# A forgetting-attention mixer: norms and running sums between the panels of the values' projection

## What was changed

The values' projection, the squares, the head sums, the running sums and the head scaling become one stage, `FoxValues`. TensorE's order in it is: panels 0 and 1; the running sums and the head sums; panel 2; the running sums spread over partitions; panel 3; the head scaling. The transposes and the logarithms of the forget gates move behind queries and keys. In the forget projection and in every projection to tokens, VectorE copies the results out before it splits the last panel. The spatial gate uses four banks, not two in turn.

```diff
@@ class ProjectTokens @@
     def vector(self, dve):
         c = self.c
-        for j in range(4):
+        for j in range(3):
             c.ahead(c.split_low, dve, self.panel0, j, 0, 4)
+        self.results(dve)
+        c.ahead(c.split_low, dve, self.panel0, 3, 0, 4)
@@ class SpatialGate @@
+    BANKS = 4, 6, 7, 5
...
         for g in range(4):
-            after(pe, self.made, g - 1)
+            if self.BANKS[g] == 5:
+                pe.wait_ge(self.zed.sem, NT)
             for i in range(NT):
-                mm = pe.matmul(c.psum[:, 6 + g % 2, i * P:(i + 1) * P], self.v[:, i, g * P:(g + 1) * P],
+                mm = pe.matmul(c.psum[:, self.BANKS[g], i * P:(i + 1) * P], self.v[:, i, g * P:(g + 1) * P],
@@ class LogForget @@
     def vector(self, dve):
...
-        c.ahead(c.split_low, dve, self.panel0, 0, 0, 1)
-        dve.wait_ge(self.loads.done.sem, self.loads.value())
         dve.wait_ge(c.panels_used.sem, self.panel0 + 1)
         dve.tensor_copy(c.up[0:FOX, 0, :], c.psum[0:FOX, bank, :]).then_inc(c.banks_freed.sem, 1)
+        dve.wait_ge(c.banks_freed.sem, self.product0 + 1)
+        dve.sem_inc(c.banks_freed.sem, 3)
+        c.ahead(c.split_low, dve, self.panel0, 0, 0, 1)
...
+class ForgetLogs(Stage):
+    def __init__(self, lf):
+        self.lf = lf
+    def tensor(self, pe):
+        self.lf.turn(pe)
+    def scalar(self, act):
+        self.lf.logs(act)
+    def vector(self, dve):
+        self.lf.forget(dve)
...
+class FoxValues(ProjectTokens):
...
+    def tensor(self, pe):
+        after(pe, self.c.banks_freed, self.product0)
+        self.panel(pe, 0)
+        self.panel(pe, 1)
+        pe.wait_ge(self.gated.made.sem, 4)
+        self.forget_sums.along(pe)
+        self.head_sums.tensor(pe)
+        self.panel(pe, 2)
+        self.forget_sums.spread(pe)
+        self.panel(pe, 3)
+        self.head_scale.tensor(pe)
+
+    def scalar(self, act):
+        c = self.c
+        self.head_sums.square_all(act)
+        for j in range(2):
+            c.ahead(c.split_high, act, self.panel0, j, 0, 4)
+        self.forget_sums.keep(act)
+        self.head_sums.scalar(act)
+        c.ahead(c.split_high, act, self.panel0, 2, 0, 4)
+        self.forget_sums.copies(act)
+        c.ahead(c.split_high, act, self.panel0, 3, 0, 4)
+        self.head_scale.scalar(act)
+
+    def vector(self, dve):
+        c = self.c
+        for j in range(2):
+            c.ahead(c.split_low, dve, self.panel0, j, 0, 4)
+        self.head_sums.vector(dve)
+        c.ahead(c.split_low, dve, self.panel0, 2, 0, 4)
+        self.results(dve)
+        c.ahead(c.split_low, dve, self.panel0, 3, 0, 4)
+        self.head_scale.vector(dve)
@@ plan @@
     qkp = add(Project(c, "e_w_qk", 8, (c.xh, c.xl), start, norm, qk))
+    add(ForgetLogs(lf))
     add(spatial)
...
-    add(HeadSquares(qk_sums))
-    vvp = add(ProjectTokens(c, "e_w_vv", (c.xh, c.xl), start, vv, norm=norm))
-    add(qk_sums)
-    add(ForgetSums(c, lf))
-    hn = add(HeadScale(c, qk_sums, [lf.gq[:] if t < 4 else c.col("e_gk") for t in range(8)]))
+    hn = HeadScale(c, qk_sums, [lf.gq[:] if t < 4 else c.col("e_gk") for t in range(8)])
+    vvp = add(FoxValues(c, "e_w_vv", start, vv, norm, spatial, qk_sums, ForgetSums(c, lf), hn))
```

More of the change, by code:

```diff
@@ L1076, in tensor, with panel @@
     def tensor(self, pe):
+        after(pe, self.c.banks_freed, self.product0)
+        for j in range(4):
+            self.panel(pe, j)
+    def panel(self, pe, j):
         c = self.c
         ah, al = self.parts
-        after(pe, c.banks_freed, self.product0)
-        for j in range(4):
[L1081 to L1092, removed]
+        n = self.panel0 + j
+        slot = n % SLOTS
+        pe.wait_ge(c.weights_split.sem, n + 1)
+        for b in range(2):
+            k = 2 * j + b
+            pe.wait_ge(self.source.ready.sem, self.source.ready0 + k + 1)
+            for i in range(self.tiles):
+                t = slice(i * P, (i + 1) * P)
+                w = slice(b * 512, (b + 1) * 512)
+                mm = three(c.nc, c.psum[:, (self.product0 + i) % RING_BANKS, :], ah[:, k, t], al[:, k, t],
+                           c.wh[:, slot, w], c.wl[:, slot, w], k == 0, k == KD - 1)
+        mm.then_inc(c.panels_used.sem, 1)
     def scalar(self, act):
@@ L1104, in vector, with results @@
         c = self.c
-        for j in range(4):
+        for j in range(3):
             c.ahead(c.split_low, dve, self.panel0, j, 0, 4)
+        self.results(dve)
+        c.ahead(c.split_low, dve, self.panel0, 3, 0, 4)
+    def results(self, dve):
+        c = self.c
         dve.wait_ge(c.panels_used.sem, self.panel0 + 4)
@@ L2303, in __init__ @@
         self.masked, self.mixed, self.made, self.high, self.ready = [c.flag(n) for n in names]
+        self.zed = c.flag("lf_z")
         self.chain = c.flag("vector_chain")
@@ L2327, in vector @@
                 ch.link(dve.tensor_tensor(t.rearrange("p (i n) -> p i n", i=NT),
-                                          c.psum[:, 6 + g % 2, :].rearrange("p (i n) -> p i n", i=NT),
+                                          c.psum[:, self.BANKS[g], :].rearrange("p (i n) -> p i n", i=NT),
                                           self.bias[:, g:g + 1, :].to_broadcast([P, NT, P]), ALU.add))
@@ L2375, in tensor, with turn @@
         mm.then_inc(c.panels_used.sem, 1)
+    def turn(self, pe):
+        c = self.c
         pe.wait_ge(c.banks_freed.sem, self.product0 + 1)
@@ L2382, in scalar, with logs @@
     def scalar(self, act):
+        self.c.ahead(self.c.split_high, act, self.panel0, 0, 0, 1)
+    def logs(self, act):
         c = self.c
-        c.ahead(c.split_high, act, self.panel0, 0, 0, 1)
         act.wait_ge(self.zed.sem, NT)
@@ L2393, in vector, with forget @@
         c = self.c
-        ch = Chain(dve, self.chain)
         bank = self.product0 % RING_BANKS
-        c.ahead(c.split_low, dve, self.panel0, 0, 0, 1)
-        dve.wait_ge(self.loads.done.sem, self.loads.value())
         dve.wait_ge(c.panels_used.sem, self.panel0 + 1)
         dve.tensor_copy(c.up[0:FOX, 0, :], c.psum[0:FOX, bank, :]).then_inc(c.banks_freed.sem, 1)
+        dve.wait_ge(c.banks_freed.sem, self.product0 + 1)
+        dve.sem_inc(c.banks_freed.sem, 3)
+        c.ahead(c.split_low, dve, self.panel0, 0, 0, 1)
+    def forget(self, dve):
+        c = self.c
+        ch = Chain(dve, self.chain)
+        dve.wait_ge(self.loads.done.sem, self.loads.value())
         dve.wait_ge(self.turned.sem, 1)
@@ L2405, in vector @@
         dve.wait_ge(self.zed.sem, NT)
-        dve.wait_ge(c.banks_freed.sem, self.product0 + 1)
-        dve.sem_inc(c.banks_freed.sem, 3)
         ch.link(dve.tensor_scalar(self.gq[:], c.col("e_gq"), 1.0 / 8, None, ALU.mult))
@@ L2413, in vector, with along @@
         dve.tensor_tensor(self.z[3], self.z[2], self.z[1], ALU.subtract).then_inc(self.lf.sem, 1)
-class ForgetSums(Stage):
+class ForgetLogs(Stage):
[7 more added lines that the diff above has]
+        self.lf.forget(dve)
+class ForgetSums:
     def __init__(self, c, lf):
         self.c, self.lf = c, lf
-    def tensor(self, pe):
+    def along(self, pe):
         c, s = self.c, self.lf
@@ L2430, in tensor, with spread @@
         mm.then_inc(s.summed.sem, 1)
+    def spread(self, pe):
+        c, s = self.c, self.lf
         pe.wait_ge(s.kept.sem, 1)
@@ L2437, in tensor, with keep @@
             mm.then_inc(s.summed.sem, 1)
-    def scalar(self, act):
+    def keep(self, act):
         c, s = self.c, self.lf
@@ L2443, in scalar, with copies @@
             s.kept.sem, 1)
+    def copies(self, act):
+        c, s = self.c, self.lf
         s.free(act)
@@ L2447, in scalar, with __init__ @@
             act.activation(s.sums[:, h, :], c.psum[:, 4 + h % 2, :], ACT.Copy).then_inc(s.kept.sem, 1)
+class FoxValues(ProjectTokens):
+    def __init__(self, c, weights, source, dest, norm, gated, head_sums, forget_sums, head_scale):
+        super().__init__(c, weights, (c.xh, c.xl), source, dest, norm=norm)
+        self.gated = gated
+        self.head_sums, self.forget_sums, self.head_scale = head_sums, forget_sums, head_scale
+    def tensor(self, pe):
+        after(pe, self.c.banks_freed, self.product0)
+        self.panel(pe, 0)
[8 more added lines that the diff above has]
+    def scalar(self, act):
+        c = self.c
+        self.head_sums.square_all(act)
[8 more added lines that the diff above has]
+    def vector(self, dve):
+        c = self.c
+        for j in range(2):
[5 more added lines that the diff above has]
+        self.head_scale.vector(dve)
 class PoolMeans(Stage):
```

## The program it belongs to

```python
def even_mixer(h, w_in, b_f, g_v, w_s, b_s, g_qn, g_kn, w_out):
    z = h @ w_in
    uv = jax.nn.gelu(z[..., :2 * A_WIDTH])
    u, v = uv[..., :A_WIDTH], uv[..., A_WIDTH:]
    ...                                            # q, k, vv: 8 heads of 64, cut from z
    f_logit = z[..., o + 3 * FOX_WIDTH:].astype(jnp.float32) + b_f.astype(jnp.float32)
    log_f = jax.nn.log_sigmoid(f_logit)
    q = rms_norm(q, g_qn)
    k = rms_norm(k, g_kn)
    y_a = chunk_gmlp(u, v, g_v, w_s, b_s)          # u * (W_s rms_norm(v) + b_s)
    y_b = forgetting_attention(q, k, vv, log_f).astype(h.dtype)
    return jnp.concatenate([y_a, y_b], axis=-1) @ w_out
```

## The kernel as it stood

| what | value |
|---|---|
| time, median of 3 runs | 2720.51 us (2719.8 to 2720.86) |
| the profiled execution's own time | 2722.52 us |
| its span | 2720.7 us |
| TensorE (PE) busy | 2603.9 us, 96% |
| VectorE (DVE) busy | 1430.1 us, 53% |
| ScalarE (ACT) busy | 946.1 us, 35% |
| mean granted TensorE clock | 0.98 |

### Its profile

How to read it: one execution, slowest core, us unless ns; L and a number is a source line. 1 busy time by engine, 2 the same in 40 slices (tenths; PEclk the granted TensorE clock), 3 DMA queues, 4 the chain that set the end, 5 groups by cost and what they waited for, 6 DMA issues and landing times.

```text
span 2720.7 us, 34006 instructions
## 1 busy us (share of the span) xinstructions
PE 2603.9 (96%) x12132; PEld 2122.1 (78%) x12132; DVE 1430.1 (53%) x2139; ACT 946.1 (35%) x1659; POOL 372.8 (14%) x313
## 2 busy tenths in 40 slices
PE   6988999999999999999998898999999999999999
PEld 5866888877777788888777786788878877688887
DVE  5896444435787544443443565544434656544422
ACT  5454332223466323222333434332222124333221
POOL 2003000011166400012100040200011050300000
PEclk9999999999999999999998998999999998999999
DMA  4202333223200232322321022233323332133322
GB/s 147 78 1 62 94 99 93 81 97 128 82 1 1 63 100 93 98 79 93 115 72 32 16 95 60 80 98 95 92 86 107 95 95 93 55 100 93 96 97 70
DMA packets 61149, 219.82 MB, mean 81 GB/s; under 512 B 7152, under 2 KB 7408, under 8 KB 60672
## 3 DMA queue, kind: packets, MB, share of 16 engines
q1 hardware_dynamic: 58896, 209.15, 24.8%
q0 software_dynamic: 2160, 9.44, 1.0%
HBM read 216.47 MB, written 2.10 MB: 80 GB/s over the span
## 4 chain that ended last, share of the span: by engine, by line
PE 84%; DVE 10%; ACT 3%; issue 1%; POOL 1%; ACTq 0%; DMA 0%; DVEq 0%; SPq 0%; POOLq 0%
PE psum L212 24%; PE psum L214 24%; PE psum L213 24%; DVE conv_out L847 3%; DVE wl L195 2%; PE psum L1904 2%; PE psum L1881 1%; ACT wh L189 1%; PE psum L1210 1%; PE psum L1158 1%; DVE x L743 1%; PE psum L2713 1%; PE psum L2109 1%; PE psum L1864 1%; PE psum L1863 1%
## 5 line engine op out<-in xcount | busy, mean ns | idle before, releaser
L212 PE MATMUL psum<-xh,wh 128*128 128x512 f32 x1880 | 739.0, 393 | 32.1 <-DVE wl L195 23.5
L213 PE MATMUL psum<-xl,wh 128*128 128x512 f32 x1880 | 735.2, 391 | 0.0
L214 PE MATMUL psum<-xh,wl 128*128 128x512 f32 x1880 | 735.0, 391 | 0.0
L189 ACT ACTIVATE wh<-raw 128x1024 fp32r<-128x1024 f32 x404 | 421.6, 1057 | 783.3 <-PE psum L214 777.1
L195 DVE TENSOR_TENSOR wl<-raw,wh 128x1024 fp32r<-128x1024 f32 x404 | 551.7, 1378 | 145.6 <-ACT wh L189 143.0
L212 PEld LDWEIGHTS psum<-xh,wh 128*128 128x128 f32 x1880 | 354.4, 189 | 108.0 <-issue 24.0
L214 PEld LDWEIGHTS psum<-xh,wl 128*128 128x128 f32 x1880 | 354.1, 188 | 75.9 <-issue 0.8
L213 PEld LDWEIGHTS psum<-xl,wh 128*128 128x128 f32 x1880 | 354.6, 189 | 74.5 <-issue 0.6
L212 PE MATMUL psum<-hidden_high,wh 128*128 128x512 f32 x704 | 276.5, 393 | 4.3 <-DVE wl L195 3.8
L213 PE MATMUL psum<-hidden_low,wh 128*128 128x512 f32 x704 | 274.2, 390 | 0.0
L214 PE MATMUL psum<-hidden_high,wl 128*128 128x512 f32 x704 | 274.0, 389 | 0.0
(11 more groups left out here) (381 smaller groups left out, 3288.6 us busy)
## 6 DMA issues: line engine op xcount, KB each, us to landing
raw<-ffn_in SPq DMA_DIRECT2D x176, 512.0 KB, 3.5
raw<-ffn_out SPq DMA_DIRECT2D x64, 448.0 KB, 4.2
raw<-ffn_out SPq DMA_DIRECT2D x32, 512.0 KB, 3.6
raw<-pw SPq DMA_DIRECT2D x24, 512.0 KB, 3.5
raw<-o_w_hgg SPq DMA_DIRECT2D x12, 512.0 KB, 4.2
raw<-w_q SPq DMA_DIRECT2D x8, 512.0 KB, 3.6
raw<-w_o SPq DMA_DIRECT2D x8, 512.0 KB, 3.5
raw<-e_w_qk SPq DMA_DIRECT2D x8, 512.0 KB, 3.5
```

Source lines behind the costliest of these rows:

```text
L189: self.nc.scalar.activation(self.wh[:, slot, :], self.raw[:, slot, :], ACT.Copy).then_inc(self.weights_high.sem, 1)
L212: nc.tensor.matmul(out, ah, bh, start=start, stop=False)
L213: nc.tensor.matmul(out, ah, bl, start=False, stop=False)
L214: return nc.tensor.matmul(out, al, bh, start=False, stop=stop)
```

## Expected

TensorE was taken as the bound, through late handovers and a lowered clock. About 9.5 us around the forget projection and 1 us in the second place sum to 10.5 us, so 2710 us; predicted 2710.5 us, range 2705 to 2717.

## Measured

New time over old: 0.9963, so close to no change.

The time fell from 2720.69 us to 2710.05 us (medians of 6 runs each); the ratio is 0.9963, with a 95% interval of 0.9954 to 0.9973, so 10.1 us less, 7 to 13 by the interval (one minus the ratio, times the time before; the savings of the experiments are worked out in the same way).

The account below looks back on a forecast made before the run.

Parts of the forecast that it names:

- The two waits around the forget projection: Before and after the forget projection: copies put first shrink each TensorE wait to about 0.85 us, 4.6 us gained.
- The clock behind these waits: After both forget-projection waits: with short waits the clock holds, so matmuls avoid 0.43 us instead of 0.23 us; 4.4 us.
- The values' stage and the gate: Values' projection, what follows it and the spatial gate: gains and losses together put at 1 us gained.
- Four banks: In the spatial gate: four banks save about 1.5 us.
- The rest of the values' stage: Values' stage: narrow matmuls only change places, nothing won; at the end something is lost before the head scaling.
- Panel 2 of the values: Values' stage: panel 2 pays for the clock lowered by narrow matmuls, instead of the spread matmuls; nothing won.
- VectorE's value copies and split: End of the values' stage: four copies (2.72 us) and a panel split now stand before the head scaling, a loss.
- The way in which it could have become slower: Values' stage: half clock through panels 2 and 3, spread and head scaling; about 2730 us; chance of slower 0.04.
- The early copies: Around the forget projection: copies first shorten two waits, 4.6 us, and hold the clock, another 4.4 us.
- the moved transposes: At the forget projection: four transposes moved away, 0.5 us gained.
- the second place: The values' projection and what follows, with the spatial gate's four banks: 1 us gained in all.

## Looking back

### Why the prediction was right in its sum, and which step was off

The kernel became 10.1 us faster (7 to 13) because three waits of TensorE are cut: two around the forget projection, from 3.22 and 3.05 us to 0.94 and 0.77 us, as VectorE now copies results out before it splits a weight panel, and one of 1.95 us in the spatial gate, which is gone with four banks instead of two. With these two edits alone, on the kernel before, it took 2712.38 us, ratio 0.9966 (0.9952 to 0.9979), beside 2710.05 us and 0.9963 for the whole change. The interleaving of sums and panels, the larger part of the diff, adds nothing that could be measured (the intervals leave room for a few us): with the sums behind the values again, and the rest of the change kept, it took 2712.17 us, ratio 0.9964.

**The two waits around the forget projection, put at 4.6 us: right.** They went from 3.22 to 0.94 us and from 3.05 to 0.77 us, together 4.6 us. With the copies moved alone the time fell by 4.4 us (1.9 to 6.8). Before, the copy that TensorE waited for stood in VectorE's queue behind a split that waits for ScalarE, though nobody needed the split's result for several panels: the copies of v, whose data were ready at 1355.5 us, began at 1357.80 us, as the split of 1356.66 us (1.23 us long) ended; in the changed kernel they began as the matmuls ended. The Trainium skill says of ScalarE and VectorE ("TensorE: Matmul & The Clock Gate", section "Architectural detail: the array is 16× 32×32, not 1× 128×128"): "ACT/DVE are strict FIFO". The trace agrees: the second copy, whose data were ready at 1365.6 us, began at 1367.94 us, behind a split of 1366.80 us.

**The clock behind these waits, "worth another 4.4 us": the step that was mis-sized.** The mechanism is there: with the waits kept but filled with matmuls whose results nobody reads, the clock stayed at 1.00 through them in the trace of that kernel. But the size was taken from one execution, and even that one holds 3.9 us: its forget projection took 6.93 us and its queries and keys 46.39 us, against 5.7 and 43.7 us at full clock. A second profile of the same kernel has the same two waits and took 5.70 and 44.99 us: 1.3 us lost. The changed kernel with VectorE's old order put back has them too, and lost 1.6 us (5.70 and 45.27 us). That is a mean of 2.3 us, an estimate from three traces. In the time, the filled waits gave 0.8 us, and at most 3.3 us by the interval. Behind the first wait the clock fell in one of the three traces, behind the second in all three: a wait of 3.22 us at the same place left it at 0.51 in the first profile and at 1.00 in the second. The Trainium skill says that the window in which the gate looks at TensorE is "free-running" and "doesn't reset when your kernel starts" ("TensorE: Matmul & The Clock Gate", section "What's actually happening"). The two profiles agree with that; no run here tests it.

**The values' stage and the gate, put at 1 us: too small, which hid the miss in the sum.** Four banks were forecast to save 1.5 us. In the traces the gate went from 6.13 to 3.93 us with the transposes added to it, and to 3.49 us without them: 2.6 us. Beyond that the gate's own wait of 1.95 us can cost clock too: in the second profile of before, the clock was at 0.50 for 3.4 us behind it, and it also fell there in the kernel with the copies moved alone. Adding the four banks to that kernel took its ratio from 0.9984 to 0.9966, about 5 us; in the traces the gate's part went from 6.95 to 3.49 us and the values' stage from 57.81 to 57.12 us, both with a clock loss in the first of the two figures.

**The rest of the values' stage: as forecast, near nothing.** Panel 2 of the values did pay for the narrow matmuls of the head sums and running sums ahead of it (0.43 us a matmul for its first 3.6 us), and the matmuls that spread the running sums were quicker for it (7.43 us instead of 9.79 us). VectorE's value copies and split did come into the chain, for 3.9 us, and the clock did not fall in that wait (1.00 over the 11.4 us). In sum 57.2 us became 56.9 us. The way in which it could have become slower, a clock that stays at half through panels 2 and 3, did not come: it was back at 1.00 from 1441.3 us.

**The sum.** That the total came out so near the forecast is luck: two misses cancelled. The early copies were to bring 9.0 us (4.6 and 4.4) and brought 4.4 us alone; all the rest was to bring 1.5 us (the moved transposes and the 1 us of the second place) and brought about 5.7 us, with some 2.5 and 3.5 us of uncertainty either way. In the traces the shorter waits and the values' stage make 7.6 us (2.3, 2.8 with the moved transposes, 2.2 and 0.3). The measured 10.1 us leave 2.5 us, within the interval, for clock that no longer falls behind any of the three places. In the traces with the old waits it cost a mean of 2.3 us around the forget projection (three traces) and of 0.8 us behind the gate's wait (four traces: nothing, nothing, 1.5 and 1.6 us), an estimate of 3.1 us together. The times settle it no more finely than "between nothing and some 4 us". The traces show no gain from the early copies in the two memory attentions, whose projection to tokens has the new order too: behind it TensorE waits 0.36, 0.59 or 0.60, and 0.84 us, one after the other, in the traces of every kernel, with either order.

### What to carry to other kernels

When an engine has both a copy that frees a bank and work for later panels in its queue, put the copy first: that reordering and two more banks for the gate were worth the whole gain within the intervals, and the interleaving of stages nothing that could be measured. Price an idle wait by its own length, and the clock that it may lose by more than one profile, or by a run with the wait filled. A result close to the forecast doesn't confirm its terms; undoing one edit at a time tests them.

### What the runs showed of the hardware

The fall of TensorE's clock behind an idle stretch is not a property of the kernel alone: behind 3.22 us of idle time it fell in one of two profiles of the same kernel, and behind 1.95 us (in the gate) also in one of two. Which wait it is may count as well, though three traces are few: behind the wait of 3.05 us it fell to 0.50 in both of these profiles, and again in the changed kernel with VectorE's old order put back. Behind the shortened waits of 0.94 and 0.77 us it stayed at 1.00 in all four kernels with early copies. The clock also fell without any gap: in the changed kernel TensorE was busy all the time from 1423.6 us on, with matmuls of 8 and 2 columns, and from 1427.7 us the clock was at 0.50. And executions of one kernel differ by some 6 us (2718.68 to 2724.24 us over 27 runs of the kernel before), so a difference of two profiles' spans (6.9 us here) is a poor measure of a change of 10 us.
